# Multiplying the pooled branch's channel map into its projection weights on TensorE, in a two-layer token mixer on 8 cores

**Trace summary.** The page is one execution under the profiler, slowest core; times in us unless marked ns, Lnnn a source line. Parts: engine busy times, 40 slices in busy tenths (PEclk is TensorE's granted clock), DMA queues, the critical chain, the costliest instruction groups (busy, mean ns, idle before and its releaser), DMA issues.

```text
span 482.6 us, 9699 instructions; the slowest of 8 cores (481.8 to 482.6 us)
## 1 busy us (share of the span) xinstructions
PE 471.9 (98%) x2642; PEld 256.0 (53%) x2642; DVE 329.6 (68%) x492; ACT 193.7 (40%) x416; POOL 194.2 (40%) x357
## 2 busy tenths in 40 slices
PE   6999999999999999999999999999999999999995
PEld 4755555555554444555555565555555444455552
DVE  3564678768776766777666778767677567656765
ACT  5742334444434432543344434335443433333334
POOL 3754235344524452443355334425553353231121
PEclk9999999999999999999999999999999999999999
DMA  7999995671101002025999686212221022101114
GB/s 213 160 156 207 219 175 89 155 218 23 23 1 23 22 2 65 7 45 92 136 142 158 88 148 115 65 46 81 73 68 45 22 66 67 43 3 45 43 45 174
DMA packets 37926, 43.08 MB, mean 89 GB/s; under 512 B 29137, under 2 KB 29265, under 8 KB 37362
## 3 DMA queue, kind: packets, MB, share of 16 engines
q0 software_dynamic: 4752, 17.04, 22.7%
q1 hardware_dynamic: 33122, 25.43, 19.0%
HBM read 44.23 MB, written 8.39 MB: 109 GB/s over the span
## 4 chain that ended last, share of the span: by engine, by line
PE 94%; ACT 1%; DMA 1%; DVE 1%; POOL 1%; issue 1%; DVEq 0%; SPq 0%; ACTq 0%; POOLq 0%
PE bank L568 68%; PE bank L633 24%; PE bank L614 1%; ACT squares L654 1%; DMA x_sb<-x_in 1%; DVE xt L738 1%; PE bank L584 0%; POOL pre L886 0%; POOL win L860 0%; PE bank L595 0%; POOL pre L883 0%; DVE x_sb L839 0%; DVE og L826 0%; ACT squares L701 0%; DVEq L484 0%
## 5 line engine op out<-in xcount | busy, mean ns | idle before, releaser
L568 PE MATMUL bank<-xs,win 128*128 128x384 bf16 (+5 forms) x1920 | 349.5, 337 | 0.1
L568 PEld LDWEIGHTS bank<-xs,win 128*128 128x128 bf16 x1920 | 187.3, 98 | 150.4 <-issue 0.9
L633 PE MATMUL bank<-wout,y 128*128 128x512 bf16 (+1 forms) x528 | 122.9, 379 | 0.0
L933 POOL TENSOR_TENSOR y<-c,sz 128x384 bf16<-128x384 f32 (+2 forms) x40 | 43.2, 1081 | 155.1 <-DVE c L769 138.0
L826 DVE TENSOR_TENSOR og<-bank,gpost 128x512 f32<-128x512 f32 (+1 forms) x66 | 45.2, 687 | 55.0 <-ACT squares L701 54.3
L633 PEld LDWEIGHTS bank<-wout,y 128*128 128x128 bf16 (+1 forms) x528 | 51.6, 98 | 57.9 <-issue 0.3
L701 ACT ACTIVATE squares<-bank 128x512 bf16<-128x512 f32 (+1 forms) x66 | 39.2, 594 | 90.9 <-PE bank L633 90.7
L673 ACT ACTIVATE c<-ch,par_sb 128x384 f32<-128x384 f32 (+2 forms) x40 | 29.2, 731 | 113.0 <-DVE ch L751 113.0
L762 DVE SCALAR_TENSOR_TENSOR c<-ch,par_sb,c 128x384 f32<-128x384 f32 (+2 forms) x80 | 51.5, 643 | 21.7 <-ACT c L673 16.8
L738 DVE SCALAR_TENSOR_TENSOR xt<-x_sb,pre,gpre 128x1024 bf16<-128x1024 f32 x32 | 41.0, 1280 | 9.7 <-POOL pre L886 6.7
L694 ACT ACTIVATE sz<-bank 128x384 f32<-128x384 f32 (+2 forms) x80 | 39.5, 503 | 15.1 <-PE bank L568 14.5
(11 more groups left out here) (50 smaller groups left out, 218.8 us busy)
## 6 DMA issues: line engine op xcount, KB each, us to landing
win<-w_in POOLq DMA_DIRECT2D x21, 512.0 KB, 12.5
x_sb<-x_in SPq DMA_DIRECT2D x16, 512.0 KB, 9.5
o<-x_sb SPq DMA_DIRECT2D x15, 512.0 KB, 2.6
wout<-w_out POOLq DMA_DIRECT2D x4, 1024.0 KB, 24.7
win<-w_in POOLq DMA_DIRECT2D x6, 256.0 KB, 6.9
gpost<-gains SPq DMA_DIRECT2D x2, 512.0 KB, 13.2
gpre<-gains SPq DMA_DIRECT2D x1, 512.0 KB, 4.5
o<-x_sb SPq DMA_DIRECT2D x2, 256.0 KB, 2.1
```

The lines of the kernel that those rows point to most:

```text
L568: mm = e.matmul(b[:, f:w], lhsT=win_sb[j][:, q, k, :], rhs=xs_of(l, i)[:, k, f:w], start=(k == 0), stop=(k == KC - 1))
L633: mm = e.matmul(bank[0:rows, :], lhsT=y_of(l, i)[:, k, at:at + rows], rhs=wout_sb[:, h, k, :], start=(k == order[0]), stop=(k == order[-1]))
L933: e.tensor_tensor(out=y_of(l, i)[:, b, fo:w], in0=c_sb[n % 2][:, fo:w], in1=sz_sb[z % 3][:, fo:w], op=ALU.mult).then_inc(ya_done, 1)
```

**Old kernel.**

- timed runs, median (lowest to highest): 484.84 us (484.80 to 484.93)
- span of the profiled execution, slowest core: 482.6 us (all cores 481.8 to 482.6)
- PE matmul busy: 471.9 us, 98%
- PE weight load busy: 256.0 us, 53%
- DVE, ACT, POOL busy: 329.6, 193.7, 194.2 us
- longest wait of PE that the trace shows: 2.7 us, in the first 12 us
- granted PE clock, all cores: 0.994 to 0.999 of full
- DMA, 43.08 MB: mean 89 GB/s; 16 engines fully busy from about 24 to 76 us

**Computes.**

```python
for l in range(DEPTH):                       # DEPTH = 2, D = 1024
    hn = rmsnorm(x, pre_norm[l])
    proj = hn @ w_in[l]                      # 1024 -> 3072: b_a, c_a, h_a, z_a, u_b, z_b, 512 columns each
    y_a = b_a * causal_conv3(c_a * h_a) * silu(z_a)
    # pooled branch: 4 groups of 128 channels, windows 2, 4, 8, 16
    p = trailing_mean(u_b, window of the group) - u_b
    y_b = einsum('bsgc,gcd->bsgd', p, w_pool[l]) * pool_scale * silu(z_b)
    x = x + rmsnorm(concat(y_a, y_b) @ w_out[l], post_norm[l])
```

**Change tried.** The weights of the pooled projection are made on the chip. For each layer and group, PE multiplies the group's 1024x128 projection weights (loaded transposed, "LU", into one buffer `wut`) by the 128x128 map, as 8 matmuls of 128 columns in two banks (stages WP 0 and WP 1); ACT and DVE copy one bank each into the block's weights. The map's matmul over tokens (BP on PE) is gone; DVE multiplies the pooled tile out of `s_sb` instead of a bank. The first block begins with the convolution's projection. The loads of a block become two (C and H; then ZB, Z and B) and an LU of 256 KB as stored, and LU waits until the WP of the group before has read the one buffer.

```diff
+    # in block(): after BZ, and after AZ
+        if maps:
+            put(("WP",) + maps + (0,))
         group(("AZ", l, j, i))
+        if maps:
+            put(("WP",) + maps + (1,))
...
     def first_block():
+        group(("AC", 0, 0, 0)) ; put(("TR", 0, 0, 1))
+        group(("AH", 0, 0, 0))
+        put(("TR", 0, 1, 1), ("AT", 0, 0, 0), ("WP", 0, 0, 0), ("WP", 0, 0, 1))
+        group(("BZ", 0, 0, 0)) ; put(("TR", 0, 2, 1))
+        group(("BU", 0, 0, 0)) ; put(*[("UH",) + b for b in following.pop(0)])
+        group(("AC", 0, 0, 1)) ; group(("AH", 0, 0, 1)) ; group(("BP", 0, 0, 0))
+        put(("AT", 0, 0, 1)) ; group(("BU", 0, 0, 1)) ; group(("BZ", 0, 0, 1))
+        group(("AZ", 0, 0, 0)) ...
         group(("BP", 0, 0, 1))
         group(("AZ", 0, 0, 1))
+        put(("WP", 0, 1, 0), ("WP", 0, 1, 1))
         group(("AB", 0, 0, 0))
         group(("AB", 0, 0, 1))
...
-    put(("LW", 0, 1, 0))
-    due.append([6, ("LP", 0, 1, 0)])
+    put(("LP", 0, 1, 0), ("LW", 0, 1, 0))
+    due.append([4, ("LU", 0, 1, 0)])
     due.append([8, ("LW", 0, 2, 0)])
-    due.append([10, ("LW", 0, 3, 0)])
+    due.append([14, ("LU", 0, 2, 0)])
+    due.append([13, ("LW", 0, 3, 0)])
     due.append([14, ("LO", 0, 0, 0)])
     due.append([17, ("LO", 0, 1, 0)])
...
-        block(0, j, 1, ..., first=True)
+        block(0, j, 1, ..., first=True, maps=(0, j + 1) if j < NJ - 1 else None)
+        if j == 1:
+            put(("LU", 0, 3, 0))
...
-            block(l, j, i, share[at], pre[at], first=at == 0)
+            block(l, j, i, share[at], pre[at], first=at == 0, maps=(1, j) if n == NT - 1 else None)
             if n == NT - 2 and at == 2:
-                put(("LG", 1, 0, 0))
+                put(("LG", 1, 0, 0), ("LU", 1, 0, 0))
+            if n == NT - 1 and j < NJ - 1:
+                put(("LU", 1, j + 1, 0))
...
     # PE
-                        e.wait_ge(d_wpool[min(l * NJ + b, 1)], 16)
-                        e.wait_ge(pb_done, n)
-                        e.matmul(bank[:, fo:w], lhsT=wpool_sb[:, l * NJ + b, :], rhs=pb_sb[n % 2][:, fo:w], start=True,
-                                 stop=True).then_inc(group_done, 1)
+                    elif kind == "WP":
+                        bank = free_bank(s)
+                        e.wait_ge(d_wpool[min(l * NJ + b, 1)], 16)
+                        e.wait_ge(*wut_landed(l, b))
+                        for k in range(NJ):
+                            at = SUB * (NJ * i + k)
+                            mm = e.matmul(bank[:, SUB * k:SUB * k + SUB], lhsT=wut_sb[:, at:at + SUB],
+                                          rhs=wpool_sb[:, l * NJ + b, :], start=True, stop=True)
+                        mm.then_inc(group_done, 1)
...
     # ACT; DVE does the same with WP 1, into NJ:KC
+                    elif kind == "WP" and i == 0:
+                        e.wait_ge(group_done, nG[s])
+                        e.activation(out=win_sb[b][:, Q_U, 0:NJ, :], in_=map_bank(s),
+                                     func=AF.Copy).then_inc(wpa_copied, 1)
...
     # GpSimd
+                    elif kind == "LU":
+                        if l + b > 0:
+                            e.wait_ge(group_done, nG[("WP", l, b - 1, 1) if b else ("WP", l - 1, NJ - 1, 1)])
+                        e.dma_start(out=wut_sb[:, :], in_=w_u[l, b, :, :]).then_inc(d_wut, 16)
                     elif kind == "LW":
-                        if l > 0:
-                            e.wait_ge(group_done, nG[("BZ", l - 1, b, NT - 1)])
-                        e.dma_start(out=win_sb[b][:, 4:6, :, :], in_=w_in[l, b, :, 4:6, :, :]).then_inc(d_wb[b], 16)
...
-                        e.dma_start(out=win_sb[b][:, 2:4, :, :], in_=w_in[l, b, :, 2:4, :, :]).then_inc(d_wc[b], 16)
+                        e.dma_start(out=win_sb[b][:, 2:NQ, :, :], in_=w_in[l, b, :, 2:NQ, :, :]).then_inc(d_wc[b], 16)
```

More of the change, by code:

```diff
@@ L34 @@
 NPAR = PC_TAB + 64
-Q_C, Q_H, Q_Z, Q_B, Q_U, Q_ZB = range(6)
+Q_C, Q_H, Q_ZB, Q_Z, Q_B, Q_U = range(6)
+NQ = 5
 def parts_of(i):
@@ L118, in norm, with block @@
             due.append([at + 4, ("TR", l, p, i)])
-    def block(l, j, i, oms, parts, first=False):
+    def block(l, j, i, oms, parts, first=False, maps=None):
         for n, p in enumerate(parts):
@@ L172, in first_block @@
     def first_block():
-        group(("BU", 0, 0, 0))
[L175 to L181, removed]
+        group(("AC", 0, 0, 0))
+        put(("TR", 0, 0, 1))
+        group(("AH", 0, 0, 0))
+        put(("TR", 0, 1, 1), ("AT", 0, 0, 0), ("WP", 0, 0, 0), ("WP", 0, 0, 1))
+        group(("BZ", 0, 0, 0))
+        put(("TR", 0, 2, 1))
+        group(("BU", 0, 0, 0))
+        put(*[("UH",) + b for b in following.pop(0)])
         group(("AC", 0, 0, 1))
         group(("AH", 0, 0, 1))
+        group(("BP", 0, 0, 0))
         put(("AT", 0, 0, 1))
+        group(("BU", 0, 0, 1))
         group(("BZ", 0, 0, 1))
-        group(("BP", 0, 0, 0))
         group(("AZ", 0, 0, 0))
@@ L197, in plan_stages @@
     early(0, 0)
-    put(("LQ", 0, Q_U, 0), ("LQ", 0, Q_C, 0))
+    put(("LQ", 0, Q_C, 0), ("LQ", 0, Q_H, 0))
     early(2, 0)
     early(3, 0)
-    put(("TR", 0, 1, 0), ("WM", 0, 10, 0), ("TR", 0, 0, 0), ("WM", 0, 16, 0), ("LQ", 0, Q_H, 0), ("LP", 0, 0, 0))
+    put(("TR", 0, 1, 0), ("WM", 0, 10, 0), ("TR", 0, 0, 0), ("WM", 0, 16, 0), ("LU", 0, 0, 0), ("LP", 0, 0, 0))
     early(0, 1)
@@ L218, in plan_stages @@
         block(0, j, 0, [], third[j - 2] if j >= 2 else [])
-        block(0, j, 1, out[0:4] if j == NJ - 1 else [], third[2] if j == NJ - 1 else [], first=True)
+        block(0, j, 1, out[0:4] if j == NJ - 1 else [], third[2] if j == NJ - 1 else [], first=True,
+              maps=(0, j + 1) if j < NJ - 1 else None)
+        if j == 1:
+            put(("LU", 0, 3, 0))
     put(("LX", 0, 0, 3), ("LX", 0, 0, 4))
@@ L258, in build_nc @@
     x_in = nc.dram_tensor("x_in", [T, D], F32, kind="ExternalInput").ap()
-    w_in = nc.dram_tensor("w_in", [DEPTH, NJ, 128, 6, KC, 128], F32, kind="ExternalInput").ap()
+    w_in = nc.dram_tensor("w_in", [DEPTH, NJ, 128, NQ, KC, 128], F32, kind="ExternalInput").ap()
+    w_u = nc.dram_tensor("w_u", [DEPTH, NJ, 128, D], F32, kind="ExternalInput").ap()
     w_out = nc.dram_tensor("w_out", [DEPTH, 2, 128, KC, HALF], F32, kind="ExternalInput").ap()
@@ L277, in build_nc @@
     nTR = count("TR")
+    nWP = count("WP")
+    nLU = count("LU")
     nOM = count("OM")
@@ L292, in build_nc @@
         total += s[2] + 1
-    groups = [s for s in plan if s[0] in ("AC", "AH", "AZ", "AB", "BU", "BZ", "BP", "OM", "TR")]
+    groups = [s for s in plan if s[0] in ("AC", "AH", "AZ", "AB", "BU", "BZ", "WP", "OM", "TR")]
+    projected = [s for s in plan if s[0] in ("AC", "AH", "AZ", "AB", "BU", "BZ")]
+    opening = {}
+    for s in projected:
+        opening.setdefault((s[1], s[3]), s)
     nG = {s: n + 1 for n, s in enumerate(groups)}
@@ L316, in build_nc @@
         wout_sb = sb("wout", [128, 2, KC, HALF], BF16)
+        wut_sb = sb("wut", [128, D], BF16)
         wpool_sb = sb("wpool", [128, DEPTH * NJ, 128], BF16)
@@ L331, in build_nc @@
         s_sb = [sb(f"s{i}", [128, UH + W], F32) for i in range(2)]
-        pb_sb = [sb(f"pb{i}", [128, W], BF16) for i in range(2)]
         xt_sb = [sb(f"xt{i}", [128, D], BF16) for i in range(2)]
@@ L340, in build_nc @@
         d_x = [[sem(f"d_x{i}_{p}") for p in range(len(PARTS[i]))] for i in range(NT)]
-        d_w0 = [sem(f"d_w0{q}") for q in range(6)]
+        d_w0 = [sem(f"d_w0{q}") for q in range(NQ)]
         d_wa = [sem(f"d_wa{j}") for j in range(NJ)]
         d_wc = [sem(f"d_wc{j}") for j in range(NJ)]
-        d_wb = [sem(f"d_wb{j}") for j in range(NJ)]
+        d_wut = sem("d_wut")
         d_wout = [sem(f"d_wout{h}") for h in range(2)]
@@ L354, in build_nc @@
         d_out = sem("d_out")
+        wpa_copied = sem("wpa_copied")
+        wpv_copied = sem("wpv_copied")
         ones_set = sem("ones_set")
@@ L426, in turn_bank, with map_bank @@
             return bank_of(s)[:, :].bitcast(BF16).rearrange("p (k c) -> p k c", k=KC)
+        def map_bank(s):
+            return bank_of(s)[:, :].rearrange("p (k c) -> p k c", k=NJ)
         def x_added_by(s):
@@ L462, in wait_squares, with map_copied, wut_landed @@
                 e.wait_ge(om_summed, nOM[old[-1]])
+        def map_copied(l, j, h):
+            return (wpv_copied if h else wpa_copied), (nWP[("WP", l, j, h)] + 1 - h) // 2
+        def wut_landed(l, j):
+            return d_wut, 16 * nLU[("LU", l, j, 0)]
         def wait_drained(e, s):
@@ L476, in wait_drained @@
                 e.wait_ge(u_copied, nB[s])
-            elif kind == "BP":
-                e.wait_ge(yb_done, nB[("BU", l, b, i)])
+            elif kind == "WP":
+                e.wait_ge(*map_copied(l, b, i))
             elif kind == "TR":
@@ L533, in weights @@
                 def weights(l, j, q):
-                    if l == 0 and j == 0:
+                    if q == Q_U:
+                        e.wait_ge(*map_copied(l, j, 0))
```

(56 more changed lines are left out.)

**Predicted.** PE was taken to bound the kernel, with matmuls filling 98% of the span: 484.8 - 3.3 (matmuls) + 12 (waiting for loads) + 0.3 (reordered start) = 493.8 us, range 489 to 498.

**Outcome.** Change in run time: +3.2%.

The changed kernel takes 500.28 us (median of 6 runs) against 484.82 us for the kernel before on the same chip: 1.0315 times as long, 95% interval 1.0303 to 1.0327, or some 15 us more. The forecast was 493.8 us in a range of 489 to 498. The side was right, the size was not. The profiled execution took 500.18 us, and its slowest core, core 7, has a span of 498.5 us against 482.6 before.

What follows compares the result with a forecast made beforehand.

Steps and rivals of the forecast that it cites:

- Forty products over tokens go, 64 short ones come, net 3.3 us less.: PE's matmuls: products over tokens, about 6.9 us, go; short ones, 3.6 us, come; net 3.3 us less.
- The queue delivers in order: Layer 0's full weight queue, 8.3 us for a MB: LU 1 lands near 40 us, LU 2 63, LU 3 78.
- The way in which the kernel could have ended faster: Small LU loads served beside the large ones, landing within some 7 us: 481.8 us; chance of faster 0.08.
- 12 us of waiting in all up to the map of group 2: Layer 0: PE wants LU 2 at 51.3 us, it lands near 63; 12 us of waiting, first wait included.
- 0.3 us for the reordered start: Start of the kernel: the reordered start adds 0.3 us to the sum.
- a wait was taken to cost its own length: On PE, 98% filled by matmuls: matmul time saved or added counts in full, and so does any new wait.
- In layer 1 the queue is nearly empty, so no wait: Layer 1: the weight queue is nearly empty, so PE has no wait there; nothing added to the sum.

**Why the prediction was wrong in size, point by point.**

The main cause of the slowdown is the place of three small loads in one full queue. In layer 0 the pooled weights of groups 1 to 3 were issued behind the large weight loads of the same or later blocks, and with those three ahead of them, two of them loaded into memory of their own so that they needn't wait for the one buffer, the kernel took 488.64 us instead of 500.44 (kernel before: 485.34). Place and memory were changed together. The prediction had this cause right; what it missed is 6.5 us more, which no single step makes up.

- *Forty products over tokens go, 64 short ones come, net 3.3 us less.* It held. From the first output product to the last stage, PE took 377.9 us instead of 379.9, and of that 1.8 us were waiting: 3.7 us less of work. The eight products with a map that went from tiles 0 and 1, and the short ones that replaced them, make up the other 0.4 us, the other way.
- *The queue delivers in order, so the load of group 1 lands near 40 us, that of group 2 near 63 and that of group 3 near 78 us.* The mechanism held, and the landings were 42.3, 64.7 and 77.6. The way in which the kernel could have ended faster, small loads served beside the large ones within some 7 us, did not come about: these took 8.6 and 15.0 us. The second was 1.7 us later than forecast, as the queue took 25.6 us for the 3.0 MB between the landing of the last weights of block 1 at 39.1 and 64.7, or 8.5 us for a MB where 8.3 was used. The weight loads from GpSimd landed in the order of issue on core 7: issued at 24.4, 24.9, 33.7, 37.7, 38.3, 47.6, 48.2, 49.7, 50.3, 53.9 and 72.6 us, they landed at 34.0, 39.1, 42.3, 48.2, 54.2, 58.2, 62.7, 64.7, 69.9, 76.5 and 77.6. One of 256 KB took 3.9 us from issue to landing in layer 1 (issued at 225.6, with none issued by GpSimd in the 10 us ahead of it), and 15.0 us behind two blocks' weights.
- *12 us of waiting in all up to the map of group 2.* Its mark was the landing, and that is what sets the pace: this map was wanted at 51.3 us and began at 64.8, 13.5 us late. With the loads ahead and the first map's copies early it began at 50.8 to 52.1 us on four cores, so the first figure was right. PE waited for less than that (9.0 us on core 7), because the rest of the 13.5 us was lost ahead of it, at the slower clock (0.66 behind each of the first two waits) and the start. With the first copies made early, the wait of 2.1 us for them vanished and the wait for the next load grew from 2.5 to 6.3 us on core 0 of another chip; the mean of cores 0 to 3 stayed (495.6 and 495.4 us). Loss ahead of a landing that is fixed costs nothing more.
- *0.3 us for the reordered start.* This was too small in itself: core 7 waits 3.15 us there for the copies of the first map, which were made behind the convolution's taps in the order of ACT and DVE, and the clock reads 0.66 in the 5 us behind it. It cost nothing in the total for the reason just given; with the loads moved, it was worth 3.8 us (499.18 to 495.34 us on the chip with the lower clocks).
- *The step that failed: a wait was taken to cost its own length.* The granted clock went from 1.00 to 0.66 behind the first two long waits on core 7 and to 0.50 behind the third, and there eight matmuls of 384 columns took 2.76 us instead of 1.46. The prediction gave the clock no term. What lay ahead of the landing at 64.7 us was swallowed; behind it, PE needed 36.9 us to the first output product on core 7, and 34.0 us (cores 0 to 3 of another chip) when its waits were filled with matmuls that nothing reads: 2.9 us that the sum didn't hold. Core 7 is the slowest and loses most; over all eight cores this loss is 0.1 to 2.9 us, and on the mean of four cores filling the waits saved some 1.5 us. From 60 to 70 us the clock read 0.69 on core 7 with the waits empty, and 1.00 on cores 0 to 3 of the other chip with them filled.
- *In layer 1 the queue is nearly empty, so no wait.* This step failed too: a load there lands 3.9, 5.6 and 5.3 us after its issue (three on core 7), but it is issued only when the block ahead has freed the one buffer and GpSimd has got to it. Core 7 waits 1.14 and 0.62 us; four of the eight cores don't wait.
- Nothing was said of the copies of the last map, for which the pooled projection of block 3 waits, 0.97 us on core 7.

The sum with measured terms, core 7: 484.8 - 3.3 + 13.5 (map of group 2 late) + 2.9 (clock behind it) + 1.0 (copy) + 1.8 (layer 1) = 500.7 us, against 500.3 measured. Of the miss, the clock is 2.9, layer 1 1.8, the late map 1.5, the copy 1.0; the 0.3 for the start goes off. That makes 6.9 against 6.5 measured. What isn't settled is how much of the 11.8 us that moving the loads is worth is the wait and how much the clock, as both go with it, and what their order would be worth without the second place in memory.

**What to carry to other kernels.**

Work moved ahead to make the steady state cheaper brings its inputs' deadline forward, and in a start-up phase where the load queue is full the place of a small load in that queue decides, not its size (256 KB took 3.9, 8.6 and 15.0 us from issue to landing): list the landings against the new deadlines, and issue first what is wanted first, into memory that is free at that time. Where a landing is fixed, savings ahead of it are worth nothing until it is moved, so test them in that order. And price a wait of the matmul engine at more than its length: here up to 2.9 us more, behind a wait of 3.82 us.

**What the runs showed of the hardware that was not expected.**

- PE's granted clock fell behind waits of only 2 to 5 us. Ahead of the first BU, WP 1 and WP 2 the eight cores of the changed kernel have 24 waits, of 2.0 to 5.1 us; in the 5 us behind them the clock read 0.50 to 0.74 after 20, and 1.00 after four. On core 7 it read 0.66 behind a wait of 2.05 us and 0.50 behind the one that ended at 64.77 us; the kernel before waited for up to 3.0 us in its first 12 us and for at most 1.3 us afterwards, and read 1.00 in every stretch from 18.6 us on, though 0.74 from 12 to 18.6 us on cores 0, 1 and 6. It isn't the same on every core: behind a wait of 3.90 us for the map of group 2, core 1 read 1.00 in the next 5 us and needed 34.1 us to the first output product.
- A second chip granted cores 4 to 7 about 0.97 in each of five kernels, and cores 0 to 3 up to 1.00. The kernel before took 499.99 us there, 484.82 us where the result was taken and 485.34 on a third. So an absolute time of the second chip says nothing beside one of the others here; the ratio to a kernel run beside it, or the spans of the cores that read up to 1.00, can be compared (cores 0 to 3, kernel before: 482.8 us there, 482.5 on the third).
